# A hybrid decoder trunk on eight cores: the depthwise convolution in eight phases with dense block matrices, and dilated attention with values projected once and one rotary block

## The chip, the cores and the metric

The kernel runs on all eight cores of one Trainium2 chip. Each core holds two of the sixteen sequences and computes them from input to output; nothing is exchanged between cores. The metric is the device time in microseconds (us) of the slowest core, lower is better; the figure for the kernel before is the median of three runs.

## The reference

The trunk has two layers of width 1024 over 2048 positions. Only three lines of the layer matter here: the columns `da_*` and `cv_*` of one input projection go to dilated attention and to a convolution.

```python
for l in range(DEPTH):
    x = x + 0.5 * swiglu_ffn(rms_norm(x, ffn1_norm[l]), ...)
    h = rms_norm(x, mix_norm[l])
    (hg_q, ..., da_q, da_k, da_v, cv_a, cv_g) = jnp.split(h @ w_in[l], ...)
    o_a, o_b = hgrn2_mixer(...), gla_mixer(...)
    o_c = dilated_attention_mixer(da_q, da_k, da_v, cos, sin)
    o_d = conformer_conv_mixer(cv_a, cv_g, conv_w[l], ...)
    x = x + jnp.concatenate([o_a, o_b, o_c, o_d], -1) @ w_out[l]
    x = x + memory_cross_attention(...)
    x = x + 0.5 * swiglu_ffn(rms_norm(x, ffn2_norm[l]), ...)
```

The attention has 4 heads of 64. Each query looks back at 128 keys in steps of 1, 4 and 16 positions, and the three results are mixed by their softmax denominators. The first 16 of a head's 64 dimensions of q and k are rotated: dimension i with i+8, by tables of cosines and sines. The convolution gates `u = a * sigmoid(gate)`, filters each of 256 channels causally with its own 31 taps, normalises over the channels and applies silu.

## The kernel before, in words

Everything is kept with features on the 128 partitions and positions along the free axis, in four position tiles of 512. Two streams of work are written down. The first (`mixer`, line 1030) holds for a sequence and a layer: the norm, keys and values of the memory, attention (`attn_group`, line 1318, once for each pair of heads), the HGRN2 groups, the convolution (`conv_group`, line 1463), the GLA group, and `tail` (line 894) with the output projection and the memory cross-attention. The second holds the feed-forward units (`f_up`, `f_down`): a unit is one position tile through one feed-forward net, 352 matmuls `ps<-FH,FW` and 176 matmuls `ps<-G,FW`, each of 512 columns. There are 32 units in six batches of 4, 4, 8, 8, 4 and 4; `program` (line 679) puts a mixer behind each of the first four, and a mixer runs beside the batch that follows. A mixer needs the whole batch before it, and a unit of the next batch needs the tail's position tile.

Nothing is executed in the order in which it is written. `emit` (line 91) records each operation as a node with its dependencies, and `finalize` (line 150) plays a list scheduler with a table of costs (`_cost`): on TensorE the mixer stream is taken first among nodes that can start within the same quarter of a microsecond, and otherwise whatever can start earliest. The result is one fixed list for each engine and one for SyncE, which issues every DMA in order; `replay` (line 285) issues them, so every instruction has line 292 or 289 in the profile. Weights come from DRAM as bf16 slabs: `FW` (4 buffers) for feed-forward, `WB` (5) for the mixers; on first use a slab is staged as f32 and cast on GpSimd. A DMA takes one of 12 semaphores in turn, and waits for the DMA that had it before. Attention, convolution and their inputs share twelve buffers `BB` of 128x2048 bf16.

Attention before, for each of the two pairs of heads: q and k are each projected twice, with the weights and with weights whose rotated columns are swapped (`swapped`, line 1330), and VectorE combines the two with the tables. k is then multiplied by a mask of each head (`KM`), so that a score matmul contracts over 128 partitions of which 64 are zero. The values are projected anew for each of the three dilations, with the positions gathered in the stationary operand. `front` (line 1392) makes the scores of one block of 128 queries and both heads (4 matmuls, or 2 where there is no previous block) and their exponentials and masks; `back` (line 1410) makes numerators and denominators with 64-column stationary operands. There are 48 such blocks for each pair of heads.

The convolution before builds 31 diagonal 128x128 matrices for each half of the channels on VectorE, and accumulates 31 matmuls of 512 columns, each with the input shifted by one position:

```python
for idx, j in enumerate(order):
    sh = 30 - j
    ...
    E("pe", "matmul", yps[:, lo:TT], DG[cc][:, j, :], self.BB[:, UB[cc], t0 + lo - sh:t0 + TT - sh],
```

## Time and profile before

| | us |
|---|---|
| median of 3 runs (lowest, highest) | 6954.43 (6943.85, 6961.72) |
| the profiled execution, its own time | 6967.75 |
| its span on the slowest core (core 7) | 6966.2 |
| spans of the eight cores | 6921.5 to 6966.2 |
| TensorE (PE) busy | 6554.6 |
| VectorE (DVE) busy | 3275.9 |
| ScalarE (ACT) busy | 3074.8 |
| GpSimd (POOL) busy | 628.7 |

The profile is read from the engine shares down to single stretches of time. Busy time of a group of matmuls contains the tail in which the next one already runs, so what a matmul costs is read from the starts of consecutive groups in the timeline: start of the next group less start of this one, divided by the count. The four mixers run from about 800 to 2050, 2050 to 3210, 3650 to 4930 and 5230 to 6412 us; before, between and after them only feed-forward units run. Letters: PE is TensorE, PEld its weight loads, SP SyncE; `ps` is PSUM, `H` the normed input, `TB` exponentials, `CB` constants.

### The profile page before, as it was taken

Reading aid. Unit: us, or ns where it says so; the run is one execution under the profiler, and the core shown is the slowest. Engines: PE = TensorE matmul, PEld = TensorE weight load, DVE = VectorE, ACT = ScalarE, POOL = GpSimd, SP = SyncE. Lnnn points to the kernel's source line nnn. Section 1 sums busy time; section 2 is a strip of 40 time slices with the busy share of each in tenths; the row PEclk is TensorE's granted clock in tenths of the full one; section 3 lists DMA queues with packets and bytes.
Section 4 is the critical chain, followed back from the end, with each engine's and each line's share of the span. In section 5 each row is a group of like instructions: output and inputs, shape, how many; then the busy total and the mean of one; then the engine's idle time right before and its main releaser. Section 6 shows DMA issues by size and latency. Waiting matters only on the chain.

```text
span 6966.2 us, 94916 instructions; the slowest of 8 cores (6921.5 to 6966.2 us)
## 1 busy us (share of the span) xinstructions
PE 6554.6 (94%) x37584; PEld 3198.6 (46%) x37584; DVE 3275.9 (47%) x5432; ACT 3074.8 (44%) x5434; POOL 628.7 (9%) x679
## 2 busy tenths in 40 slices
PE   5799999998889999999999999999998999999999
PEld 2244555443336544444445544444445544444444
DVE  4233456563345666433334674633434674633333
ACT  3243435553343555434343554543433465543443
POOL 2100101011121032000001010100002110000000
PEclk8899989999999999999999999999999999999999
DMA  7756634247783355565565233465567432355444
GB/s 237 227 168 183 174 93 122 92 125 215 229 256 117 96 177 169 165 214 172 166 191 152 88 112 107 152 216 191 163 195 225 141 118 87 121 182 169 152 146 141
DMA packets 733307, 1122.90 MB, mean 161 GB/s; under 512 B 45344, under 2 KB 447040, under 8 KB 731840
## 3 DMA queue, kind: packets, MB, share of 16 engines
q1 hardware_dynamic: 732864, 1116.82, 51.9%
q8 instruction: 299, 4.90, 0.3%
q14 instruction: 144, 1.18, 0.1%
HBM read 927.84 MB, written 188.81 MB: 160 GB/s over the span
## 4 chain that ended last, share of the span: by engine, by line
PE 82%; DVE 6%; DMA 5%; ACT 3%; issue 3%; POOL 1%; SPq 0%; POOLq 0%; DVEq 0%; ACTq 0%
PE ps L292 82%; DVE H L292 2%; ACT FT L292 2%; DMA WS<-ffn_w_up 1%; DMA BB<-xd 1%; DVE FH L292 1%; DMA FT<-x 1%; DVE XT L292 1%; DMA WS<-ffn_w_down 1%; DVE BB L292 1%; DVE FT L292 1%; ACT TP L292 1%; POOL FW L292 1%; ACT TB L292 0%; DMA FW<-wd_ffn_w_up 0%
## 5 line engine op out<-in xcount | busy, mean ns | idle before, releaser
L292 PE MATMUL ps<-FH,FW 128*128 128x512 bf16 x11264 | 2641.7, 385 | 143.8 <-DVE FT L292 60.2
L292 PEld LDWEIGHTS ps<-FH,FW 128*128 128x128 bf16 x11264 | 1080.7, 99 | 1433.6 <-issue 83.5
L292 PE MATMUL ps<-G,FW 128*128 128x512 bf16 x5632 | 1338.5, 385 | 31.1 <-POOL FW L292 26.3
L292 PE MATMUL ps<-H,WB 128*128 128x512 bf16 (+1 forms) x4992 | 1154.5, 386 | 57.6 <-DVE H L292 39.9
L292 ACT ACTIVATE FT<-ps 128x512 f32<-128x512 f32 x736 | 438.7, 597 | 1397.5 <-PE ps L292 1381.6
L292 DVE TENSOR_TENSOR FT<-ps,FT 128x512 f32<-128x512 f32 x704 | 484.0, 688 | 1052.3 <-ACT FT L292 1028.6
L292 PEld LDWEIGHTS ps<-G,FW 128*128 128x128 bf16 x5632 | 540.1, 99 | 664.0 <-issue 38.8
L292 PEld LDWEIGHTS ps<-H,WB 128*128 128x128 bf16 (+1 forms) x4992 | 484.5, 99 | 661.5 <-issue 55.3
L292 DVE TENSOR_TENSOR G<-ps,FT 128x512 bf16<-128x512 f32 x704 | 485.1, 689 | 368.5 <-PE ps L292 358.5
L292 ACT ACTIVATE FT<-FT,CF 128x512 f32<-128x512 f32 x704 | 507.6, 721 | 18.9
L292 PE MATMUL ps<-BB 128*128 128x128 bf16 (+6 forms) x2704 | 497.6, 309 | 11.7 <-DVE SS L292 7.8
L292 DVE SCALAR_TENSOR_TENSOR XT<-ps,XT 128x512 f32<-128x512 f32 x256 | 175.3, 690 | 679.1 <-PE ps L292 678.3
L292 ACT ACTIVATE TB<-ps 128x512 bf16<-128x512 f32 (+2 forms) x592 | 311.1, 537 | 400.2 <-PE ps L292 396.8
L292 ACT ACTIVATE FT<-FT 128x512 f32<-128x512 f32 x744 | 467.5, 628 | 18.3
L292 POOL CAST FW<-WS 128x1024 bf16<-128x1024 f32 (+2 forms) x304 | 297.6, 983 | 1569.7 <-PE ps L292 963.2
L292 ACT ACTIVATE TB<-BB 128x512 bf16<-128x512 f32 (+1 forms) x288 | 164.2, 599 | 474.3 <-DMA BB<-xd 233.9
L292 PEld LDWEIGHTS ps<-BB 128*128 128x128 bf16 (+1 forms) x2704 | 239.4, 105 | 275.8 <-issue 26.2
L292 POOL CAST WB<-WS 128x1024 bf16<-128x1024 f32 (+1 forms) x130 | 138.7, 1068 | 2344.7 <-PE ps L292 1968.4
L292 PE MATMUL ps<-WB,H 128*128 128x128 bf16 x5120 | 332.9, 223 | 2.2 <-ACT BB L292 2.2
L292 PEld LDWEIGHTS ps<-WB,H 128*128 128x128 bf16 x5120 | 316.8, 112 | 32.3 <-ACT BB L292 3.1
L292 ACT ACTIVATE FTB<-XT 128x512 bf16<-128x512 f32 x320 | 189.9, 622 | 277.4 <-PE ps L292 233.5
L292 DVE TENSOR_TENSOR BB<-ps,BB 128x512 f32<-128x512 f32 x256 | 173.7, 688 | 266.4 <-PE ps L292 250.9
(96 smaller groups left out, 5276.3 us busy)
## 6 DMA issues: line engine op xcount, KB each, us to landing
FW<-wd_ffn_w_up SPq DMA_DIRECT2D x616, 512.0 KB, 3.7
FW<-wd_ffn_w_down SPq DMA_DIRECT2D x448, 352.0 KB, 3.4
WB<-wdm SPq DMA_DIRECT2D x416, 256.0 KB, 3.8
WS<-ffn_w_up SPq DMA_DIRECT2D x176, 512.0 KB, 6.1
BB<-xd SPq DMA_DIRECT2D x128, 512.0 KB, 7.4
wd_ffn_w_up<-FW SPq DMA_DIRECT2D x88, 512.0 KB, 7.0
xd<-XT SPq DMA_DIRECT2D x64, 512.0 KB, 6.0
wdm<-WB SPq DMA_DIRECT2D x128, 256.0 KB, 6.3
```

The lines of the kernel that those rows point to most:

```text
L292: ins = getattr(e, fn[0])(*fn[1], **fn[2])
```

## The change

Two parts of the mixer are rewritten; the feed-forward units, the HGRN2 and GLA groups and the tail stay as they are.

**Convolution.** The gated input is written with positions split by their remainder mod 8 (`p (s m)`), sent to DRAM (`UD`), and read back so that a partition holds one phase and one of 16 channels: 8 phases x 16 channels fill 128 partitions, in 16 channel groups of 256 positions. One group is then 5 matmuls with dense 128x128 matrices, one for each step back of 8 positions, of 256 to 252 columns. GpSimd makes the matrices from a packed table (`cw`); statistics use a mask over 16 channels; the result goes through DRAM again (`OD`) and GpSimd puts the positions back in order.

**Attention.** q and k are projected once, the rotated 16 columns of all 8 (head, q or k) are gathered into one extra weight block and projected once more; the partner is found by `stream_shuffle`, and 8 DMAs put the rotated rows over the unrotated ones. Values are projected once for each pair of heads, written to DRAM (`VD`) and read back in three orders: 1 DMA for dilation 1, 4 for 4, 16 for 16. Scores contract over 64 partitions, the two heads on the two halves and into two PSUM banks; a step of `front` and `back` takes 2 blocks, or 4 at dilation 16, so 20 steps replace 48.

```diff
-            def front(bid):
...
-                for h in range(2):
-                    for kb in kbs:
-                        kn = n - 1 + kb
-                        E("pe", "matmul", s4[:, h, kb, :], self.BB[:, KM[h], tok(r, kn)], self.BB[:, QR, tok(r, n)], start=True, stop=True,
...
+    def attn_all(self, l):
...
+        for cc in range(2):
+            wi, w, wk = self.load_slab("w_in", l, 2320 + cc * 128, 128)
+            for tt in range(NT):
+                pi, ps, pk = self.ps_get()
+                for q4 in range(4):
+                    tb = tt * 4 + q4
+                    for k in range(8):
+                        E("pe", "matmul", ps[:, q4 * 128:(q4 + 1) * 128], self.H[:, k, tb * 128:(tb + 1) * 128], w[:, k, :], start=(k == 0), stop=(k == 7),
...
+            E("sp", "dma_start", out=self.VD[cc].rearrange("(b p) c -> p b c", p=128), in_=vn, reads=self.bbk(VN), writes=[("VD", cc)], dma=True)
...
+            pi, ps, pk = self.proj_fm(RW, rwk, tt)
...
+            E("dve", "stream_shuffle", t1, t0, mask, reads=[t0k], writes=[t1k])
...
+                    E("sp", "dma_start", out=self.BB[h * 64:h * 64 + 16, bufs[cc], :], in_=self.BB[g * 16:(g + 1) * 16, RR, :],
...
+    def attn_cc(self, cc, QR, KR, allq, allk):
...
+        for pi_, d in enumerate((1, 4, 16)):
+            nbs = 16 // d
+            src = self.VD[cc].rearrange("(n i r) c -> i r n c", r=d, i=128)
...
+            for r in range(d):
...
+                E("sp", "dma_start", out=vv[pi_][:, r * nbs:(r + 1) * nbs, :], in_=src[:, r, :, :], reads=[("VD", cc)], writes=[key], dma=True,
...
+            per = 4 if d == 16 else 2
...
+                        E("pe", "matmul", S_[h][1][:, sl_ * 128:(sl_ + 1) * 128], self.BB[p0:p0 + 64, KR, tok(r, n - 1 + kb)], self.BB[p0:p0 + 64, QR, tok(r, n)],
...
     def conv_group(self, l):
...
-                    E("pe", "matmul", yps[:, lo:TT], DG[cc][:, j, :], self.BB[:, UB[cc], t0 + lo - sh:t0 + TT - sh],
...
+            E("sp", "dma_start", out=self.UD[cc * 128:(cc + 1) * 128, :], in_=self.BB[:, UB[cc], :], reads=self.bbk(UB[cc]),
...
+                E("sp", "dma_start", out=uvw[h][sp * CC:(sp + 1) * CC, :, :], in_=udv[sp, :, h * hg:(h + 1) * hg, :], reads=[("UD", h)],
...
+                E("pool", "tensor_tensor", T.rearrange("p (d r c) -> p d r c", d=CD, c=CC), eye,
...
+                for dl in range(CD):
+                    E("pe", "matmul", yps[:, q * CM + dl:(q + 1) * CM], T[:, dl * 128:(dl + 1) * 128], uvw[h][:, g % hg, 0:CM - dl],
...
+                    E("sp", "dma_start", out=odv[sp, :, h * hg:(h + 1) * hg, :], in_=uvw[h][sp * CC:(sp + 1) * CC, :, :], reads=[("UP", h, sp)] + self.bbk(UU[h]),
...
+            E("sp", "dma_start", out=self.BB[:, OP[h], :], in_=self.OD[h * 128:(h + 1) * 128, :], reads=[("OD", h, sp) for sp in range(CP)],
```

`emit` gets a list `after`: a DMA that fills part of a buffer waits for its former users without taking the whole buffer's key.

TensorE's list in the convolution of the third mixer (second layer, first sequence; `H,WB` are the projections, `FH,FW` and `G,FW` feed-forward, `TB,CB` the statistics), before:

```order
L292 MATMUL ps<-H,WB 128x512 x8
L292 MATMUL ps<-BB 128x512 x31
L292 MATMUL ps<-TB,CB 128x512 x2
L292 MATMUL ps<-FH,FW 128x512 x20
L292 MATMUL ps<-BB 128x512 x31
```

and of the change, from the last projections on:

```order
L299 MATMUL ps<-H,WB 128x512 x128
L299 MATMUL ps<-G,FW 128x512 x26
L299 MATMUL ps<-BB 128x256
L299 MATMUL ps<-BB 128x255
L299 MATMUL ps<-BB 128x254
L299 MATMUL ps<-BB 128x253
L299 MATMUL ps<-BB 128x252
L299 MATMUL ps<-FH,FW 128x512 x4
```

A run of 31 matmuls for half the channels and one position tile has become runs of 5 for 16 channels and all positions, and 26 feed-forward matmuls stand between the last projection and the first of them.

TensorE's list in the same mixer's attention (`ps<-BB` scores, `TB,BB` numerators, `TB,CB` denominators), before:

```order
L292 MATMUL ps<-BB 128x128 x4
L292 MATMUL ps<-G,FW 128x512 x7
L292 MATMUL ps<-BB 128x128 x4
L292 MATMUL ps<-WB,H 128x128 x16
L292 MATMUL ps<-TB,BB 64x128 x2
L292 MATMUL ps<-TB,CB 64x128 x2
```

and of the change:

```order
L299 MATMUL ps<-FH,FW 128x512 x4
L299 MATMUL ps<-BB 128x128 x8
L299 MATMUL ps<-FH,FW 128x512 x12
L299 MATMUL ps<-TB,BB 64x128 x2
L299 MATMUL ps<-TB,CB 64x128 x2
```

Scores stand in runs of 8 instead of 4, and the value projections `WB,H` no longer stand among them.

SyncE's list where the same mixer's values go through DRAM, of the change (`WS`, `wdm` are staging of mixer weights; the kernel before has only those and the feed-forward loads here):

```order
L299 DMA vd<-BB 128x16x128
L299 DMA WS<-w_in 128x8x128
L299 DMA wdm<-WB 128x1024
L299 DMA BB<-vd 128x4x128 x4
L299 DMA BB<-vd 128x128 x16
L299 DMA vd<-BB 128x16x128
```

Twenty reads stand right behind the write on which they wait, ahead of the next weight loads.

## Rows read from the trace of the kernel before

**Rows 1.** The page, busy time of each engine (share of the span, instructions).

```profile
PE 6554.6 (94%) x37584; PEld 3198.6 (46%) x37584; DVE 3275.9 (47%) x5432; ACT 3074.8 (44%) x5434; POOL 628.7 (9%) x679
```

**Rows 2.** The page, chain that ended last, by engine.

```profile
PE 82%; DVE 6%; DMA 5%; ACT 3%; issue 3%; POOL 1%; SPq 0%; POOLq 0%; DVEq 0%; ACTq 0%
```

**Rows 3.** Busy time in each mixer's stretch: PE, PEld, DVE, ACT, POOL, clock, DMA, GB/s.

```profile
800.00:2050.00 1250.00, 1164.03 (x7007) 573.38 (x7008) 626.12 (x1079) 553.57 (x1021) 148.75 (x154) 0.95 0.53 155
2050.00:3210.00 1160.00, 1128.71 (x7130) 568.07 (x7129) 616.35 (x1054) 539.35 (x991) 152.28 (x172) 0.99 0.53 163
...
3650.00:4930.00 1280.00, 1259.48 (x7794) 631.12 (x7793) 655.52 (x1128) 600.70 (x1091) 112.93 (x120) 1.00 0.48 148
...
5230.00:6412.00 1182.00, 1131.31 (x7193) 579.08 (x7192) 632.86 (x1096) 561.70 (x1036) 114.72 (x132) 0.98 0.48 148
```

**Rows 4.** The same view, instructions with tile FW alone: PE, PEld, POOL, clock, DMA, GB/s.

```profile
3210.00:3650.00 440.00, 413.65 (x1857) 181.57 (x1856) 0.00 (x0) 0.98 0.54 171
...
5230.00:6412.00 1182.00, 516.41 (x2151) 201.24 (x2149) 67.92 (x72) 0.98 0.48 148
```

**Rows 5.** Groups by form: counts, busy us and mean ns of one, idle before.

```profile
L292 PE MATMUL ps<-H,WB 128*128 128x512 bf16 x4864 | 1124.4, 386 | 57.6 <-DVE H L292 39.9 <-POOL WB L292 14.2 <-DVE TB L292 1.5
L292 PE MATMUL ps<-WB,H 128*128 128x128 bf16 x5120 | 332.9, 223 | 2.2 <-ACT BB L292 2.2
L292 PE MATMUL ps<-BB,WB 128*128 128x256 bf16 x256 | 31.0, 281 | 3.7 <-DVE BB L292 3.7
```

**Rows 6.** Timeline, PE, third mixer: convolution (start us, us, what, count).

```profile
4232.29 6.87 PE L292 MATMUL ps<-BB 128*128 128x512 bf16 x31
4238.99 0.59 PE L292 MATMUL ps<-TB,CB 128*128 128x512 bf16 x2
```

**Rows 7.** Timeline, PE, third mixer: value projections, then scores at dilation 1.

```profile
3867.81 5.75 PE L292 MATMUL ps<-WB,H 128*128 128x128 bf16 x100
3873.40 0.72 PE L292 MATMUL ps<-BB 128*128 128x128 bf16 x10
3873.95 0.22 PE L292 MATMUL ps<-WB,H 128*128 128x128 bf16 x1
```

**Rows 8.** Timeline, PE, third mixer: scores at dilation 4, then at 16.

```profile
3776.05 0.63 PE L292 MATMUL ps<-BB 128*128 128x128 bf16 x4
3776.50 0.63 PE L292 MATMUL ps<-WB,H 128*128 128x128 bf16 x8
...
3928.74 0.63 PE L292 MATMUL ps<-BB 128*128 128x128 bf16 x2
3929.19 1.05 PE L292 MATMUL ps<-FH,FW 128*128 128x512 bf16 x4
```

**Rows 9.** Timeline, PE, first mixer: GLA state matmuls on 64 partitions.

```profile
1509.34 0.29 PE L292 MATMUL ps<-BB 64*128 64x128 bf16 x4
1509.57 0.23 PE L292 MATMUL ps<-BB,D 128*128 128x64 bf16 x2
```

**Rows 10.** Timeline, PE, third mixer: denominators, last before the scores.

```profile
3926.06 0.30 PE L292 MATMUL ps<-TB,BB 128*64 128x128 bf16 x4
3926.17 0.31 PE L292 MATMUL ps<-TB,CB 128*64 128x128 bf16 x4
3926.41 0.64 PE L292 MATMUL ps<-BB 128*128 128x128 bf16 x4
```

**Rows 11.** DMA issues: count, KB each, median us from issue to landing.

```profile
xd<-XT SPq DMA_DIRECT2D x64, 512.0 KB, 6.0
...
WB<-wdm SPq DMA_DIRECT2D x2, 32.0 KB, 2.0
```

**Rows 12.** Waits: who waited for whom, us in total, times, longest.

```profile
ACT TB L292 <- DMA BB<-xd: 233.9, 25, 20.1
...
PE ps L292 <- DVE H L292: 41.0, 18, 5.7
```

**Rows 13.** Groups by form, GpSimd: products with a broadcast, as the new matrices are.

```profile
L292 POOL TENSOR_TENSOR TB<-BB,CF 128x512 bf16<-128x512 bf16 x64 | 70.4, 1102 | 667.7 <-DVE BB L292 375.8 <-PE ps L292 265.5 <-DVE SS L292 21.4
```

More of the change, by code:

```diff
@@ L89, in _dma_us, with emit @@
         return o.shape[0] * _nelem(o) * b / 190e3
-    def emit(self, eng, fn, reads=(), writes=(), signal=True, dma=False):
+    def emit(self, eng, fn, reads=(), writes=(), signal=True, dma=False, after=()):
         self.ninstr += 1
@@ L119, in emit @@
         nid = node.id
+        for r in after:
+            t = self.lastw.get(r)
+            if t is not None and t != nid:
+                node.deps.add(t)
+            for t in self.readers.get(r, ()):
+                if t != nid:
+                    node.deps.add(t)
         for r in reads:
@@ L425, in _pack_params, with _pack_conv @@
         pv[:, b + PV_GLB:b + PV_GLB + 1] = _fm(inp["gla_gate_b"][l], 1)
-        pv[:, b + PV_CVB:b + PV_CVB + 2] = _fm(inp["conv_b"][l], 2)
-        pv[:, b + PV_CVG:b + PV_CVG + 2] = _fm(inp["conv_ln_g"][l], 2)
-        pv[:, b + PV_CVBB:b + PV_CVBB + 2] = _fm(inp["conv_ln_b"][l], 2)
-        cw = np.asarray(inp["conv_w"][l], np.float32)
-        for cc in range(2):
-            pv[:, b + PV_CVW + cc * 31:b + PV_CVW + cc * 31 + 31] = cw[:, cc * 128:(cc + 1) * 128].T
     pv[:, PV_FINAL:PV_FINAL + 8] = _fm(inp["final_norm"], 8)
     return pv
+CP = 8
+CC = 128 // CP
+CG = 256 // CC
+CD = (30 + CP - 1) // CP + 1
+CM = S // CP
+CW_B = CG * CD * CP
+CW_G = CW_B + CG
+CW_BB = CW_G + CG
+CW_NG = CW_BB + CG
+CW_NB = CW_NG + CG
+CW_N = CW_NB + CG
+def _pack_conv(inp):
+    out = np.zeros((DEPTH, 128, CW_N), np.float32)
+    for l in range(DEPTH):
+        w = np.asarray(inp["conv_w"][l], np.float32)
+        b = np.asarray(inp["conv_b"][l], np.float32)
+        g = np.asarray(inp["conv_ln_g"][l], np.float32)
+        bb = np.asarray(inp["conv_ln_b"][l], np.float32)
+        for sp in range(CP):
+            for gi in range(CG):
+                ch = slice(gi * CC, (gi + 1) * CC)
+                rows = slice(sp * CC, (sp + 1) * CC)
+                for dl in range(CD):
+                    for r in range(CP):
+                        lag = CP * dl + r - sp
+                        if 0 <= lag <= 30:
+                            out[l, rows, (gi * CD + dl) * CP + r] = w[30 - lag, ch]
+                out[l, rows, CW_B + gi] = b[ch]
+                out[l, rows, CW_G + gi] = g[ch]
+                out[l, rows, CW_BB + gi] = bb[ch]
+    return out
 WNAMES = ["ffn1_w_up", "ffn1_w_down", "w_in", "w_out", "cross_wq", "cross_wkv", "cross_wo",
@@ new lines, in attn_cc @@
+    def attn_cc(self, cc, QR, KR, allq, allk):
+        E = self.E
+        CB = self.CB
+        V = [self.bbp.get() for _ in range(3)]
+        vv = [self.BB[:, x, :].rearrange("p (b c) -> p b c", c=128) for x in V]
+        vks = []
+        for pi_, d in enumerate((1, 4, 16)):
+            nbs = 16 // d
+            src = self.VD[cc].rearrange("(n i r) c -> i r n c", r=d, i=128)
+            ks = []
+            for r in range(d):
+                key = ("VV", V[pi_], r)
+                E("sp", "dma_start", out=vv[pi_][:, r * nbs:(r + 1) * nbs, :], in_=src[:, r, :, :], reads=[("VD", cc)], writes=[key], dma=True,
+                  after=self.bbk(V[pi_]))
+                ks.append(key)
+            vks.append(ks + self.bbk(V[pi_]))
+        NUMb, _ = self.bbp.get_pair()
+        DENb, _ = self.bbp.get_pair()
@@ L1454, in attn_group @@
+            ng = 16 // per
+            for g in range(ng):
+                front(g)
+                if self.att_lag and g > 0:
+                    back(g - 1)
+                if not self.att_lag:
+                    back(g)
+            if self.att_lag:
+                back(ng - 1)
         for tt in range(NT):
@@ new lines, in conv_group @@
+        odv = self.OD.rearrange("(g c) (s m) -> s c g m", c=CC, s=CP)
+        for h in range(2):
+            for sp in range(CP):
+                E("sp", "dma_start", out=uvw[h][sp * CC:(sp + 1) * CC, :, :], in_=udv[sp, :, h * hg:(h + 1) * hg, :], reads=[("UD", h)],
+                  writes=[("UP", h, sp)], dma=True, after=self.bbk(UU[h]))
+        upk = [[("UP", h, sp) for sp in range(CP)] + self.bbk(UU[h]) for h in range(2)]
+        t_i = self.bbp.get()
+        YB = [self.bbp.get() for _ in range(4)]
@@ new lines, in conv_group @@
+        self.tpp.free(mi)
+        for x in YB + [t_i, cw_i]:
+            self.bbp.free(x)
+        OP = [self.bbp.get(), self.bbp.get()]
+        OD = [self.bbp.get(), self.bbp.get()]
+        for h in range(2):
+            E("sp", "dma_start", out=self.BB[:, OP[h], :], in_=self.OD[h * 128:(h + 1) * 128, :], reads=[("OD", h, sp) for sp in range(CP)],
+              writes=self.bbk(OP[h]), dma=True)
+            E("pool", "tensor_copy", self.BB[:, OD[h], :].rearrange("p (m s) -> p s m", s=CP), self.BB[:, OP[h], :].rearrange("p (s m) -> p s m", s=CP),
+              reads=self.bbk(OP[h]), writes=self.bbk(OD[h]))
@@ L1556, in conv_group @@
+        for x in UU + OP:
             self.bbp.free(x)
```

439 lines of the change are left out of this document (226 added, 213 removed).

## Prediction

> **What bounds the kernel now.** I read the engine shares first, then the chain of waits, then each mixer's stretch. TensorE is busy 94% of the span, VectorE 47%, ScalarE 44%, GpSimd 9% [rows 1], and 82% of the chain that ended last lies on TensorE [rows 2]. A mean over stages can mislead, so the stretches matter: in the four mixers TensorE idles only 86, 31, 21 and 51 us of 1160 to 1280 [rows 3], together 189 us. The reader should see why: whenever the mixer waits for something, the fixed list has put feed-forward matmuls there. Of the 440 us between the second and the third mixer, 414 are feed-forward [rows 4]. So a mixer's latency is mostly covered, and what shortens the kernel is time on TensorE itself. I price matmuls from the starts of consecutive groups, since the busy times of groups contain overlapping tails.
>
> **The change part by part**, over all four mixers; the sum is made against the profiled execution, 6967.75 us, which is 13 us above the median of 6954.43.
>
> *Convolution.* Before: 4 mixers x 4 tiles x 2 halves x 31 = 992 matmuls. 31 of them take 6.70 us, 0.216 each [rows 6], so 214 us. (240 of them, in the first tile, are up to 30 columns shorter; I neglect that.) After: 4 x 16 x 5 = 320 of 252 to 256 columns. The near row gives 31.0 / 256 = 0.121 us with tails [rows 5]; half of 0.216 is 0.108. I take 0.108, as these too stand in rows, hence 35 us. Gain 179, at least 175. The statistics change from 64 matmuls of 512 columns to 128 of 256: nothing.
>
> *q and k.* Before 256 matmuls of 512 columns in each mixer, after 128 for q and k and 32 for the rotary block: 384 fewer. They belong to the 4864 of the projections [rows 5], which run at the convolution's 0.216: gain 83.
>
> *Values.* 768 of 128 columns in each mixer become 256: 2048 fewer of the 5120 [rows 5]. A run of 100 takes 5.59 us, 0.056 each [rows 7]; the whole group gives 332.9 / 5120 = 0.065 with tails. I take the run: gain 115, at most 133. The Trainium skill (TensorE: Matmul & The Clock Gate, section Back-to-back issue gap) states for streams with weight loads about 81 ns at 128 columns and 131 ns at 512; by these, with a 256-column matmul at about 0.1 us as an estimate between them, the three terms would be 98, 50 and 166, and the sum below 63 us smaller. The rows above contradict both figures here, 216 ns against 131 and 56 against 81, so I keep the rows.
>
> *Scores.* Their number stays. For a pair of heads 62 at dilation 1 cost 0.055 [rows 7], 56 at dilation 4 cost 0.1125, 32 at dilation 16 cost 0.225 [rows 8]: 3.4 + 6.3 + 7.2 = 16.9 us, eight times is 135. After, the two heads use 64 partitions each, alternate, and write different banks. Four such matmuls of the GLA group took 0.23 us together, way out included [rows 9]; one after another at 0.056 they would take 0.22 without it. So the halves overlap, and I take half: gain 68. The bounds are 0 (the strided reads do not overlap) and 68.
>
> *Changes between tile shapes.* The denominators follow each other at 0.11 us, but the scores come 0.24 after the last [rows 10]: 0.13 for leaving 64-column tiles, and I estimate as much for entering. 384 blocks x 0.26 = 100 us. After: 160 steps x (0.26 + about 0.2 for the 64-partition scores, an estimate from rows 9, where the way out costs about 0.12) = 75. Gain 25, between -25 and 60.
>
> *GpSimd.* 64 products of 640 elements: 1.1 us for 512 [rows 13], so about 1.4 and 22 us in each mixer, where GpSimd is busy at most 152 of 1160 us [rows 3]. The groups' matmuls need only 9 us and only three matrix buffers exist, so TensorE's list can wait a few us there; this goes with the hand-offs. 32 strided products for the phases, 16 shuffles and the row copies replace 128 products with the tables and 64 head masks; VectorE and ScalarE stay near half busy [rows 3], behind TensorE: nothing.
>
> *Hand-offs through DRAM.* New are, in each mixer, about six places where work waits for a write and then a read: the values of each pair, the rotated rows, both halves of the phases, and the result. Their price lies between 0 (feed-forward covers all) and all of it: 6.0 us for a write and 2.0 for a small read [rows 11] x 24 = 192. The nearest row is the mixer's present reading of x: ScalarE waited 233.9 us for it, and TensorE 41.0 for the norm that follows, 0.175 of it [rows 12]. I take 192 x 0.175 = 34. If the cover is gone, it is 192. The 356 new DMAs also queue on SyncE ahead of feed-forward weights, which have four buffers in advance.
>
> The sum: 179 + 83 + 115 + 68 + 25 = 470 saved, 34 lost; 6967.75 - 436 = 6532, and 13 off for the median: **6518 us**. Next in line on TensorE are the feed-forward matmuls, which nothing changes.
>
> **The rivals.**
>
> *A, the hand-offs show.* The list was laid out by a table of costs; where a DMA lands later than the table says, TensorE stands still although feed-forward work is there, because its list is fixed. All 192 instead of 34: 6676. For it speaks that twenty reads stand directly behind the write they need; against it, that weights handed over in the same way cost the mixers almost nothing today [rows 3].
>
> *B, the heads do not overlap* in the score matmuls, as two strided streams might share what makes dilation 16 four times slower than dilation 1 [rows 7, 8]. 68 lost: 6586. Rows 9 speak against it, but their operands are contiguous.
>
> *C, slower.* SyncE issues in order, and a DMA waits for the one that had its semaphore. In each mixer 42 reads of values, 32 pieces of the convolution and 8 row strips are small. If each held the queue for its 2.0 us [rows 11] with feed-forward weights behind it and TensorE waiting for those, that is 82 x 2.0 x 4 = 656 us: 7174. It decides the sign from 436 / 328 = 1.33 us exposed for each piece. The Trainium skill (DMA: Bandwidth & Descriptors, section Rules for kernel authors) is on this side: it wants many small transfers joined and calls anything under 64 KB mostly overhead. By that rule these pieces cost their full latency; no run here shows whether TensorE waits for it. Against it: twelve can be under way, and the loads need one piece of FW in 16 matmuls x 0.216 = 3.5 us.
>
> *D, the saved time cannot be used.* Beside the first and the last mixer runs a batch of only 4 units, 2112 matmuls; the last mixer's stretch holds 2151 feed-forward matmuls [rows 4], so its cover is used up exactly. If those two mixers keep their length by their own chain of waits, their half of the 470 is idle time instead: 235 lost, 6753. Against it, the mixer's own chain shrinks too: 20 steps of attention for 48, and TensorE was full in those stretches.
>
> **How the numbers follow.** The forecast gets 0.60, B 0.13, A 0.13, D 0.10, C 0.04. The forecast's own range goes from 6431 (values at 0.065, +18; tile shapes at 60, +35; no hand-off shown, +34) to about 6635 (tile shapes at -25, half of the hand-offs' 192 plus a few us on GpSimd). 6430 to 6700 takes in B and A and leaves out D and C, 0.14, and something of the edges. A measurement of this kernel can tell about 0.3%, 21 us, from no change. Faster by more: the forecast, A, B and D, 0.96. Slower by more: 0.03 of C. Within: 0.01, where C is mild.
>
> **What would show it.** TensorE busy near 6554 - 470 = 6085 us and still about 93% of a shorter span. 320 matmuls of 252 to 256 columns with starts 0.11 apart; score matmuls of `64*128` in pairs, with dilation 16 near 0.11 each (B: 0.22). Idle time of TensorE in the four mixers near 189 + 34 us; 350 or more says A or D: waits for `vd`, `ud` or `od` say A, long idle stretches with a feed-forward batch finished early say D. SyncE waiting on small reads while FW buffers stand empty says C. The forecast is wrong if busy time falls by less than 400 us, or if idle time grows by more than 100.

## The result and the profile after

The changed kernel takes 6730.76 us (median; lowest run 6713.40), the kernel before, run beside it, 6949.14: a ratio of 0.9677 with a 95% interval of 0.9646 to 0.9708. It is 218 us faster. Forecast were 436, and 6730.76 lies 31 us above the range. In some executions the four cores of one die show a lower granted clock and a longer time: the ratio is of executions without this, and the experiments below compare the median span of the four cores of a die without it.

First the page after: busy time of TensorE and the other engines, and the chain that ended last (they answer to [rows 1] and [rows 2]).

```profile
PE 6196.7 (92%) x34544; PEld 2912.2 (43%) x34544; DVE 3124.9 (46%) x5186; ACT 3054.1 (45%) x5394; POOL 756.5 (11%) x719
```

```profile
PE 76%; DVE 7%; DMA 6%; ACT 4%; issue 3%; POOL 2%; SPq 1%; POOLq 0%; DVEq 0%; ACTq 0%
```

Busy time of TensorE fell by 358 us, from 6554.6, where 470 were forecast, and the chain, which had been TensorE for 82% of the span, is so for 76%: other engines and DMAs now end some waits. The span shown fell by 230.5 us, from 6966.2 to 6735.7. Next the four mixers' stretches after (columns: window, length, then busy us and count of PE, PEld, DVE, ACT, POOL; granted clock, DMA share, GB/s), as in [rows 3].

```profile
800.00:1960.00 1160.00, 1052.77 (x6175) 491.63 (x6174) 592.95 (x1002) 543.52 (x997) 175.28 (x156) 0.93 0.58 171
1960.00:3110.00 1150.00, 1063.34 (x6395) 506.00 (x6394) 580.79 (x1006) 537.32 (x988) 190.55 (x188) 0.95 0.60 174
3560.00:4790.00 1230.00, 1189.66 (x7125) 565.86 (x7123) 624.34 (x1086) 597.59 (x1086) 141.33 (x128) 0.99 0.53 164
5060.00:6174.00 1114.00, 1023.47 (x6372) 499.50 (x6372) 585.82 (x1025) 547.64 (x1010) 146.50 (x142) 0.97 0.52 160
```

TensorE is idle in them for 107.2, 86.7, 40.3 and 90.5 us, together 324.7; it was 189.

Where did the time go? Charge each matmul the time to the next one's start, less TensorE's idle time, and sum by what it works on. Both columns are of the slowest core of the profiled execution (core 7 before, core 5 after); the 15 us ahead of the first matmul stand under "all other".

| us of TensorE's span | before | after | change | forecast |
|---|---|---|---|---|
| convolution | 213.3 | 38.7 | -174.6 | -179 |
| projections (with q, k, rotary block) | 1082.7 | 1009.7 | -73.0 | -83 |
| values | 302.0 | 176.9 | -125.1 | -115 |
| scores | 144.5 | 90.3 | -54.2 | -68 |
| numerators and denominators (changes of tile shape) | 134.4 | 135.1 | +0.7 | -25 |
| feed-forward, same 16,896 matmuls | 3788.7 | 3839.8 | +51.1 | 0 |
| all other (statistics included) | 904.4 | 921.3 | +16.9 | 0 |
| idle | 396.2 | 523.9 | +127.7 | +34 |
| span | 6966.2 | 6735.7 | -230.5 | -436 |

So the removed work was counted nearly right. The 206 us that are missing are 94 of idle time, 68 in the feed-forward and the other matmuls, which the forecast left as they were, 26 of tile shapes and 14 of scores, and 4 net in the rest.

The rows that answer to [rows 5] (groups by form: count, busy us and mean ns of one, idle before it):

```profile
L299 PE MATMUL ps<-H,WB 128*128 128x512 bf16 x4480 | 1048.6, 390 | 92.7 <-DVE H L299 49.4 <-ACT BB L299 30.6 <-POOL WB L299 3.6
L299 PE MATMUL ps<-WB,H 128*128 128x128 bf16 x3072 | 189.7, 222 | 9.4 <-ACT TP L299 8.7 <-ACT TB L299 0.7
L299 POOL TENSOR_TENSOR BB<-CB,BB 128x640 bf16<-128x640 bf16 x64 | 82.6, 1321 | 99.1 <-PE ps L299 83.1 <-DVE BB L299 15.9
L299 POOL COPY BB<-BB 128x2048 bf16<-128x2048 bf16 x8 | 76.0, 9551 | 100.7 <-DMA BB<-od 100.7
```

A product of the matrices took 1.32 us, where the forecast had 1.4. The last row is new: GpSimd's copy that brings the phases back into order, 9.55 us each. Then TensorE's timeline in the third mixer (start, duration, what, count): a convolution group and, beside the attention, eight score matmuls at dilation 1, 4 and 16, each time with what follows on TensorE.

```profile
4106.23 0.71 PE L299 MATMUL ps<-BB 128*128 128x256 bf16 x5
4106.77 1.03 PE L299 MATMUL ps<-FH,FW 128*128 128x512 bf16 x4
...
3716.00 0.40 PE L299 MATMUL ps<-BB 64*128 64x128 bf16 x8
3716.33 2.76 PE L299 MATMUL ps<-FH,FW 128*128 128x512 bf16 x12
...
3730.23 0.64 PE L299 MATMUL ps<-BB 64*128 64x128 bf16 x8
3730.80 0.25 PE L299 MATMUL ps<-TB,BB 128*64 128x128 bf16 x2
...
3764.30 1.15 PE L299 MATMUL ps<-BB 64*128 64x128 bf16 x8
3765.38 2.76 PE L299 MATMUL ps<-FH,FW 128*128 128x512 bf16 x12
```

Five matmuls of the convolution take 0.54 us from start to next start, 0.108 each, the figure of the forecast. Eight scores take 0.33, 0.57 and 1.08 us: at dilation 16 0.135 each against 0.225 before [rows 8]. The two heads do overlap, as the forecast had it.

**Two stretches of a mixer hold the new idle time.** I cut each mixer into its attention and the "way back", from the last gate matmul of the last HGRN2 group to the first matmul of the mixer's tail, in which the convolution's result returns. Between the two lie HGRN2 and the convolution, behind the way back the tail. First the four attentions after (columns as above), then the same stretch of the fourth mixer before, then the sum of the four before.

```profile
793.00:1036.00 243.00, 236.31 (x1948) 119.58 (x1946) 123.38 (x223) 122.53 (x219) 13.55 (x15) 0.99 0.55 159
1998.00:2228.00 230.00, 216.62 (x1837) 107.26 (x1836) 113.44 (x205) 107.94 (x193) 26.14 (x34) 0.98 0.55 161
3619.00:3872.00 253.00, 248.43 (x1994) 121.47 (x1990) 129.77 (x229) 114.96 (x206) 12.43 (x13) 0.99 0.48 143
5119.00:5352.00 233.00, 201.72 (x1736) 99.84 (x1735) 116.70 (x199) 102.31 (x184) 56.58 (x63) 0.94 0.72 207
```

```profile
5298.00:5543.00 245.00, 244.98 (x2321) 153.79 (x2320) 144.71 (x257) 99.39 (x190) 56.88 (x64) 1.00 0.54 163
...
sum 1042.00, PE 1038.27 PEld 639.68 DVE 570.35 ACT 402.73 POOL 118.46; mean PE 259.57 PEld 159.92 DVE 142.59 ACT 100.68 POOL 29.61
```

Idle in the attentions: 959.00 - 903.09 = 55.9 us, before 1042.00 - 1038.27 = 3.7. The fourth loses 31.3 alone. GpSimd does the same work there before and after (56.88 and 56.58 us: it casts the next feed-forward's weights, and a DMA load precedes each cast), but the stretch in which it stands has 585 fewer matmuls, and DMA went from 0.54 to 0.72. The way back, after and before:

```profile
sum 996.00, PE 893.26 PEld 422.76 DVE 585.05 ACT 519.94 POOL 207.23; mean PE 223.32 PEld 105.69 DVE 146.26 ACT 129.98 POOL 51.81
```

```profile
sum 854.00, PE 821.73 PEld 398.42 DVE 518.85 ACT 460.77 POOL 125.81; mean PE 205.43 PEld 99.60 DVE 129.71 ACT 115.19 POOL 31.45
```

Idle 102.7 us against 32.3. These two places gained 52 and 70, together 123 of the 127.7. By the same cut HGRN2 and the convolution gained 12 (38 against 26), and the tails lost 4 (79 against 83). The shown cores are not special: on the other cores whose matmul records are complete the attentions have 53 to 57 us after and 2 to 4 before, the ways back 100 to 103 and 30 to 33. What ends the waits (us in total, times, longest): TensorE's for cast weights before, TensorE's after, and SyncE's own queue after:

```profile
PE ps L292 <- POOL FW L292: 75.8, 46, 5.1
...
PE ps L299 <- POOL FW L299: 116.6, 77, 10.0
...
SPq L299 <- DMA ud<-BB: 10.0, 4, 3.7
SPq L299 <- DMA vd<-BB: 4.3, 3, 2.9
SPq L299 <- DMA od<-BB: 0.9, 3, 0.3
```

TensorE waits most for cast weights (116.6 us, 75.8 before), not for the small pieces: SyncE stood 15.2 us at the three new buffers. And the timeline of the first mixer's return, all engines:

```profile
1356.95 18.78 POOL L299 COPY BB<-BB 128x2048 bf16<-128x2048 bf16 x2
1356.98 9.71 DVE L299 TENSOR_TENSOR_SCAN TP<-CB,TP 128x512 f32<-128x512 bf16 x1 [1.77 <-ACT TP L299]
1366.73 8.93 DVE L299 TENSOR_TENSOR TP<-TP 128x512 f32<-128x512 f32 x1
...
1377.87 0.61 PE L299 MATMUL ps<-H,WB 128*128 128x512 bf16 x1 [15.97 <-ACT BB L299]
```

A scan that elsewhere takes 1.22 us lasted 9.71, the product behind it (elsewhere 0.69) 8.93: each ends with one of GpSimd's copies, and TensorE then has waited 15.97 us for the result of that chain. In the third mixer an operation of VectorE with one operand in PSUM took its usual time during such a copy (4187.18 to 4196.50):

```profile
4188.43 0.69 DVE L299 TENSOR_TENSOR G<-ps,FT 128x512 bf16<-128x512 f32 x1 [4.16 <-PE ps L299]
```

The Trainium skill (SBUF — State Buffer, section Who interferes with whom) says that a VectorE instruction with two SBUF inputs contends with a GpSimd instruction that reads SBUF, and that the port pair which they share is an exclusive lock. The trace agrees: 9.71 and 8.93 us beside 0.69. It met only the two copies of the first mixer; during the other six no VectorE operation with both inputs in SBUF started. In the second mixer casts of weights stand behind the copies instead, and TensorE's longest wait for a cast, 10.0 us, lies there:

```profile
2553.78 9.71 POOL L299 COPY BB<-BB 128x2048 bf16<-128x2048 bf16 x1
2563.09 1.71 POOL L299 CAST FW<-WS 128x768 bf16<-128x768 f32 x2
...
2564.19 1.89 PE L299 MATMUL ps<-G,FW 128*128 128x512 bf16 x4 [10.03 <-POOL FW L299]
```

### The profile page after: what moved, and what is told of

Read it like the earlier page. It is cut to its first block, busy times and chain, and to the rows that moved or that the text cites. A ratio compares the mean times of both kernels' runs of the same rounds, so it can differ in the third digit from the quotient of the medians.

```text
span 6735.7 us, 89328 instructions; the slowest of 8 cores (6653.7 to 6735.7 us)
## 1 busy us (share of the span) xinstructions
PE 6196.7 (92%) x34544; PEld 2912.2 (43%) x34544; DVE 3124.9 (46%) x5186; ACT 3054.1 (45%) x5394; POOL 756.5 (11%) x719
## 4 chain that ended last, share of the span: by engine, by line
PE 76%; DVE 7%; DMA 6%; ACT 4%; issue 3%; POOL 2%; SPq 1%; POOLq 0%; DVEq 0%; ACTq 0%
PE ps L299 76%; DVE H L299 2%; ACT FT L299 2%; DVE BB L299 1%; DMA WS<-ffn_w_up 1%; POOL BB L299 1%; SPq L299 1%; DVE FH L299 1%; DMA WS<-ffn_w_down 1%; POOL FW L299 1%; ACT TP L299 1%; DVE XT L299 1%; DMA FW<-wd_ffn_w_down 1%; DMA FT<-x 1%; DVE FT L299 1%
## 5 line engine op out<-in xcount | busy, mean ns | idle before, releaser
L299 PE MATMUL ps<-H,WB 128*128 128x512 bf16 (+1 forms) x4608 | 1079.4, 390 | 95.1 <-DVE H L299 49.4
L299 PEld LDWEIGHTS ps<-H,WB 128*128 128x128 bf16 (+1 forms) x4608 | 451.1, 100 | 662.9 <-issue 80.1
L299 ACT ACTIVATE TB<-BB 128x512 bf16<-128x512 f32 (+1 forms) x352 | 200.0, 602 | 553.4 <-DVE BB L299 272.5
L299 ACT ACTIVATE TB<-ps 128x512 bf16<-128x512 f32 (+2 forms) x528 | 284.6, 579 | 252.3 <-PE ps L299 250.6
L299 DVE TENSOR_TENSOR BB<-ps,BB 128x512 f32<-128x512 f32 x288 | 195.6, 688 | 318.5 <-PE ps L299 290.8
L299 POOL TENSOR_TENSOR TB<-BB,CF 128x256 bf16<-128x256 bf16 (+1 forms) x192 | 153.7, 807 | 1392.7 <-DVE BB L299 708.8
L299 PE MATMUL ps<-TB,CB 128*64 128x128 bf16 (+2 forms) x1808 | 261.8, 268 | 46.5 <-ACT TB L299 42.6
L299 PE MATMUL ps<-BB,WB 128*128 128x512 bf16 (+1 forms) x1280 | 280.2, 371 | 13.5 <-DVE BB L299 6.6
L299 ACT ACTIVATE BB<-ps 128x512 bf16<-128x512 f32 (+2 forms) x256 | 148.6, 593 | 291.8 <-PE ps L299 259.1
```

The source lines that it names most:

```text
L299: ins = getattr(e, fn[0])(*fn[1], **fn[2])
```

## The experiments

The kernels are compared by one level in us: the median span of the four cores of a die at the usual clock, taken over all such dies. By it the kernel before has 6926 to 6934 beside the experiments, the changed kernel 6688 in its own runs and 6685 as control (E8, the changed kernel again beside E5 to E7). The recorded expectations go by the slowest core, so their 6731 for the changed kernel is 6685 here. A ratio to the kernel before stands where there is one. Idle time in the two stretches, attention and way back, is of one core of the profiled execution (core 1 in most), with 55.9 and 102.7 us for the changed kernel, 56.5 and 103.1 for the control, and 3.7 and 32.3 before.

**E1 and E2: each part alone.** The other part is put back as it was before.

```diff
 E1: attn_all of the kernel before, conv_group of the changed one
 E2: attn_all of the changed kernel, the convolution of the one before
```

> The convolution of the change alone, with the attention of the kernel before; nothing is left out. The changed kernel is 218 us faster than the kernel before (6731 against 6949), where its TensorE work shrank by 409 us outside the feed-forward matmuls. Theory 1, the hand-offs of the convolution (its reads and writes through DRAM and the GpSimd copy that puts the positions back) take most of what was lost: TensorE saves the convolution's 176 us, and loses about 65 us of standing still and 25 us of lower clock, so about 6860 (gain 60 to 110). Theory 2, the saved time cannot be used in the first and last mixer: with only part of the work removed the cover is still there, so the part alone gains nearly all it saves, about 6800 (gain 140 to 180), and both parts together gain much less than the sum of their gains.

> The attention of the change alone, with the convolution of the kernel before; nothing is left out. TensorE's savings by the trace of the changed kernel: q and k 73, values 125, scores 53, together 251 us. Theory 1 (the loss is the convolution's): about 6730 (gain 190 to 240), and the two parts' gains add up to the whole within 50 us. Theory 2 (the cover is used up): about 6715 (gain 220 to 250), and with the convolution alone the sum of the gains is 380 or more, far above the 218 of both.

E1: 6865 (ratio 0.9909, 0.9880 to 0.9938), 67 us gained where its terms were about 175, as theory 1 had it; idle 3.0 and 96.9. E2: 6759, a gain of 173, below what either theory expected; idle 51.4 and 35.1. 67 + 173 = 240, and both together gave 6926 - 6685 = 241 in the control. The two losses are separate, each in the stretch of its own part, and rival D falls: if a mixer had a length of its own that neither part alone could reduce, the gains would not add.

**E3: the way back's copy on ScalarE, in four pieces.**

```diff
-E("pool", "tensor_copy", <OD as p s m>, <OP as p s m>)
+for tt in range(NT):
+    E("act", "activation", <512 columns of OD as p s m>, <of OP>, AF.Copy)
```

> The changed kernel with one edit: the copy that puts the positions of the convolution back in order runs on ScalarE in four pieces instead of once on GpSimd (9.55 us each, 8 of them); nothing is left out. Theory 1, the copy holds up VectorE and the casts and products queued behind it on GpSimd, and TensorE behind those: the gaps of 16, 10 and three of 4 to 5 us of TensorE at the copies go, with some clock: about 6680 (30 to 70 us below the changed kernel's 6731). Theory 2, the copy is beside other work: 6731 within 15.

6682 (ratio 0.9655, 0.9631 to 0.9678): no gain to be told from the control, where theory 1 had 30 to 70; idle 61.2 and 96.0. The timeline of the second mixer shows why: four pieces take 9.29 us, and TensorE now waits for ScalarE.

```profile
2501.74 9.29 ACT L299 ACTIVATE BB<-BB 128x512 bf16<-128x512 bf16 x4
2511.71 3.60 PE L299 MATMUL ps<-H,WB 128*128 128x512 bf16 x8 [8.62 <-ACT BB L299]
```

So it was not GpSimd alone: the copy is as long on ScalarE, and the wait only moved.

**E4 and E9: the list's prices corrected, on the changed kernel and on the one before.** The order of the work comes from a table of costs. Nothing else is changed.

```diff
+if op == "tensor_tensor":
+    return 0.05 + n * 0.002
+if op == "tensor_copy" and n == 2048:
+    return 9.6
...
-free[e] = st + 0.1
+free[e] = st + 0.4
```

> The changed kernel with the list scheduler's prices corrected by its trace: a GpSimd product 0.05 us + 2 ns an element, the reorder copy 9.6 us, a DMA issue 0.4 us of SyncE instead of 0.1; the same instructions in another order; nothing is left out. Theory A, the fixed list does not fit the real times, and TensorE stands still although feed-forward work is there: the list places feed-forward work at the hand-offs, TensorE's idle time falls from 524 to about 440 us: about 6650. Theory D, no work is left to place there: 6731 within 20.

> The kernel before with the same corrected prices in its list scheduler as in the run with corrected prices of the changed kernel (a GpSimd product 0.05 us + 2 ns an element, a DMA issue 0.4 us of SyncE); same instructions, another order; nothing is left out. There the changed kernel gained about 50 us. Theory A, the misfit of the list is what the change brought (new products, new copies, many small DMAs): the kernel before gains less than 15 us. Rival, the list was as wrong before, and the correction is a gain of its own: the kernel before gains 35 us or more, and the misfit explains nothing of the missing gain.

E4: 6637, 48 below the control, way back 74.2; TensorE's idle time in all fell to 492 to 514 us (control 525 to 550), less than half of the fall that was expected. E9: 6908 (0.9961, 0.9945 to 0.9977), 19 below its own, between the two theories. The difference, about 30 of the 48, is put down to the change, an estimate: its new operations stood in the list at prices far from what they take (the 9.55 us copy at about 2). Which of the three prices did it was not separated.

**E5: the copy in another form in each mixer.** It reads with a stride and writes contiguously, or as before.

```diff
+form = (("dve", "write strided"), ("dve", "read strided"),
+        ("act", "read strided"), ("pool", "read strided"))[mixer]
```

> The changed kernel with the reorder copy in another form in each mixer, four pieces of 512 elements for each half: first mixer VectorE with the write strided (8 elements apart, as now on GpSimd), second VectorE with the write contiguous and the read strided, third ScalarE with the write contiguous, fourth GpSimd with the write contiguous; nothing is left out. In the run with the copy on ScalarE and the write strided a piece took 2.32 us (9.29 for 4). Theory 1, the strided write makes it slow, on whatever engine: about 2.3 us in the first mixer, 0.6 or less in the second and third, 1 or less in the fourth. Theory 2, an element apart costs the same on the read side: over 2 us in all four. Time of the whole: 6675 to 6715.

6654, 31 below the control. The timeline's rows, first to fourth mixer:

```profile
1375.89 4.73 DVE L299 COPY BB<-BB 128x512 bf16<-128x512 bf16 x4
...
2518.65 2.10 DVE L299 COPY BB<-BB 128x512 bf16<-128x512 bf16 x4
...
4112.10 4.00 ACT L299 ACTIVATE BB<-BB 128x512 bf16<-128x512 bf16 x4
...
5567.60 9.47 POOL L299 COPY BB<-BB 128x512 bf16<-128x512 bf16 x8
```

The form with the strided write costs about twice the form with the strided read on each engine: 4.73 against 2.10 us for four pieces on VectorE (the other four pieces there took 6.34 and 3.26), 9.29 (E3) against 4.00 on ScalarE, and 9.55 for a whole copy against 9.47 / 2 = 4.7 on GpSimd. On VectorE a written-strided piece is 1.2 to 1.6 us, not the 2.3 expected. The two forms differ in more than the side: the strided write steps by 8 elements, the strided read by 256, so the runs do not tell the side from the step.

**E6: no way back.** The output stays in phases.

```diff
-odv writes, OP reads, the copy OP -> OD; return OD
+return UU
```

> The changed kernel without the convolution's way back: its result is not written to DRAM, read back and put in order of position; the output projection takes the tiles as they are, phases on the partitions. This leaves the reordering out. Theory 1, the way back (16 writes, 2 reads, 2 copies of 9.5 us in each mixer) is what TensorE waits for between the gate matmul of the last group and the tail: its idle time there, 101 us over the four mixers against 32 before, falls to about 40, and the time by 60 to 90 us, to about 6650. Theory 2, it is VectorE's and ScalarE's work on the convolution's result, which comes in one burst: idle time there stays above 85 and the time within 25 us of the changed kernel.

6624, 61 below the control; the way back's idle time falls from 103.1 to 55.7, where about 40 was expected, and the attentions' stays (53.7). That is 47 of the 70 us new in this stretch; E13 below shows where most of the rest lies.

```profile
sum 899.00, PE 843.34 PEld 402.39 DVE 551.37 ACT 508.04 POOL 131.55; mean PE 210.83 PEld 100.60 DVE 137.84 ACT 127.01 POOL 32.89
```

**E7 and E13: less staging of feed-forward weights.** In E7 layer 1's second network uses weights that layer 0 has left in bf16 in DRAM, so the fourth mixer casts none; in E13 all later networks use the first one's.

```diff
-load_pair(wup, l, j)
+load_pair(wup, 0 if pre == "ffn2" else l, j)      (E7)
+load_pair("ffn1_w_up", 0, j)                      (E13; load_down likewise)
```

> The changed kernel with the feed-forward weights of the second net of layer 1 taken from layer 0's bf16 copies: it leaves out loading and casting that net's own f32 weights, which falls into the fourth mixer's attention (88 + 64 casts). Theory 1, in the fourth mixer's attention TensorE waits for the casts of feed-forward weights, since less attention work stands between the loads: idle time there falls from 31 to 5 us or less, and elsewhere stays. Theory 2, it waits for the values and the rotated rows that go through DRAM: idle time there stays above 20. Time: about 6640 by theory 1 (the staging also slows other places), 6690 by theory 2, against 6731.

> The changed kernel with all feed-forward units taking the first net's bf16 weights: it leaves out loading and casting the f32 weights of the three later nets. TensorE stands still 56 to 59 us in the four attentions (3 before the change); with one net's staging left out the fourth mixer's share fell from 32 to 13.5. Theory 1, staging is behind all of it: 15 us or less in the four attentions. Theory 2, the rest is the values and rotated rows on their way through DRAM: 30 us or more. The time is about 6560 either way, since staging is left out in other stretches too, and is not the point.

E7: 6657, 28 below the control; the attentions' idle time is 41.8 (fourth mixer: 15.4, from 32.5, between the two theories). E13: 6531, and these four attentions:

```profile
sum 980.00, PE 948.71 PEld 471.41 DVE 499.91 ACT 477.60 POOL 26.23; mean PE 237.18 PEld 117.85 DVE 124.98 ACT 119.40 POOL 6.56
```

31.3 us idle, 25 less than the control: the staging, load and cast together, is about half of the 52 that the attentions gained. It is part of the way back's loss too, which falls from 103.1 to 82.0. Nearly all of that is in the second mixer, first in the control, then in E13:

```profile
2488.00:2723.00 235.00, 200.93 (x1254) 96.38 (x1253) 139.15 (x232) 120.87 (x224) 59.22 (x47) 0.95 0.55 171
...
2515.00:2756.00 241.00, 232.96 (x1413) 110.91 (x1413) 146.67 (x253) 132.84 (x247) 36.59 (x18) 0.98 0.46 139
```

34.1 us idle against 8.0. With E6 that makes 47 + 21 of the 70. E13 saves more elsewhere, since staging was paid in other stretches as well; its level is no measure of this term.

**E14: the attention's hand-offs left out.**

```diff
-src = self.VD[cc]    (written in this mixer)
+src = self.V0[cc]    (written in the first mixer)
-dma_start rotated rows of RR into the pair's buffers
```

> The changed kernel with the attention's hand-offs left out: the 8 transfers of rotated rows are gone (no rotation of q and k), and in the later three mixers the values are read from what the first mixer wrote, so that no read waits for its write. Theory 1 (staging): TensorE still stands still 45 us or more in the four attentions, time within 25 us of the changed kernel. Theory 2 (the hand-offs): 30 us or less there, and 30 to 50 us less time.

Idle 37.9 and 91.3: another part of the attentions' loss, 18.6 us less than the control's 56.5, between the two theories. The level is 6658 on cores 0 to 3 (granted clock 0.967 to 0.972), 27 below the control; cores 4 to 7 of the same execution, at 0.960 to 0.963, have 6690.

**E15: E6, E13 and E14 together.** This asks whether the two stretches are explained.

> All three leavings-out together: no later staging, no hand-offs in attention, no way back of the convolution. If nothing else stands behind the new idle time, TensorE stands still at most 12 us in the four attentions and about 56 us between the gate matmuls and the tails (as without the way back alone).

6423, and TensorE's granted clock is back at 0.977 to 0.983. The attentions and the ways back:

```profile
sum 944.00, PE 930.44 PEld 465.97 DVE 495.24 ACT 472.13 POOL 26.89; mean PE 232.61 PEld 116.49 DVE 123.81 ACT 118.03 POOL 6.72
```

```profile
sum 911.00, PE 877.58 PEld 425.26 DVE 570.38 ACT 521.29 POOL 102.97; mean PE 219.40 PEld 106.31 DVE 142.59 ACT 130.32 POOL 25.74
```

13.6 and 33.4 us idle, nearly the 3.7 and 32.3 of before. The way back is far below the 56 expected, since the staging's part goes as well. Ten us of the attention stay unexplained.

**E10, E11, E12, E16: a better version, and two that change its list.** E10 is E4 with the copy on VectorE, reading with the stride; E16 is E10 again. E11 puts the convolution directly behind the attention. E12 lets DMAs land 0.8 us later in the list's table, nearer to their measured latency.

```diff
 E10: E4 and
+for tt in range(NT):
+    E("dve", "tensor_copy", <512 columns of OD as p m s>, <of OP as p m s>)
 E11: E10 and
+od = self.conv_group(l)    (directly behind oc = self.attn_all(l))
 E12: E10 and
-t0 = max(st + 1.2, dma_free); n.finish = max(st + n.dur, dma_free + 0.8)
+t0 = max(st + 2.0, dma_free); n.finish = max(st + n.dur, dma_free + 1.6)
```

> The changed kernel with both edits that gained: corrected prices in the list, and the reorder copy on VectorE in four pieces with the write contiguous (0.55 us a piece); nothing is left out. If the copy's length and the list's ignorance of it are the same loss, the two gains (about 50 and 30) overlap: 55 us below the changed kernel, about 6665; if they are separate: 75 or more, about 6645.

> The kernel with corrected prices and the contiguous copy, and the convolution written ahead of the HGRN2 groups instead of behind them, so that its way back lies beside 500 us of other mixer work; nothing is left out. Theory 1, what is left of TensorE's standing still between the last group's gate and the tail (56 us without any way back, 32 before) comes from the convolution's place just ahead of the tail: idle time there falls below 45 and the kernel gains 20 us or more on the one with both edits. Theory 2, the loss is work that ScalarE and VectorE have to do in any place: it moves to the place where the convolution now lies, gain under 10.

> The kernel with corrected prices and the contiguous copy, and the scheduler's DMAs landing 0.8 us later (2.0 us before the data moves and 1.6 behind it, for 1.2 and 0.8); nothing is left out. Theory A, reads that stand directly behind the write they need still arrive later than the list believes (a read of the convolution's result lands after 5.6 us, where the list has 4.8): 10 to 30 us less. Rival: within 10, since TensorE waits at those places for ScalarE and VectorE and not for a DMA.

> The kernel with corrected prices and the contiguous copy on VectorE once more, for its ratio to the kernel before: its undisturbed cores stood at 6588 to 6624 us, so 6620 to 6635 for the slowest core, 0.954 of the kernel before.

E10: 6607 (lowest run 6625.34), 78 below the control, near the sum of E4's 48 and E5's 31. Idle 50.0 and 63.7. E16 gave 6622, 63 below, so how far the two gains add is known to some 15 us; its slowest cores (6662.89 and 6667.75) lie above the 6620 to 6635 expected. It is the best version that computes everything, about 310 us below the kernel before; no interval was taken.

E11: 6679, 72 slower than E10, where neither theory had it slower. The way back itself shrank to 25.6, but over HGRN2 and convolution together (E11, then E10) idle time rose from 32.0 to 78.5:

```profile
sum 1237.00, PE 1158.52 PEld 575.23 DVE 852.81 ACT 737.53 POOL 251.55; mean PE 289.63 PEld 143.81 DVE 213.20 ACT 184.38 POOL 62.89
```

```profile
sum 1096.00, PE 1063.97 PEld 535.96 DVE 719.08 ACT 653.29 POOL 237.57; mean PE 265.99 PEld 133.99 DVE 179.77 ACT 163.32 POOL 59.39
```

The loss moved with the convolution. E12: 6700 (0.9694, 0.9666 to 0.9722), 93 slower than E10, with 65.1 and 80.3 idle; here too both theories missed. A landing time nearer to the measured one made the list worse; how, these runs do not show.

## Why the prediction was right and wrong

*What bounds the kernel, and the sign:* right. TensorE's work bounded it, and removing matmuls made it faster, by half of what was forecast. The terms of removed work came out; the terms for what shows once that work is gone did not.

*Convolution, q and k, values:* right. 174.6 of 179, 73.0 of 83, 125.1 of 115. These are 373 of 377 us. By the page of the Trainium skill that the forecast set aside (TensorE: Matmul & The Clock Gate, section Back-to-back issue gap: about 81 ns at 128 columns, 131 at 512) they would have been 63 us smaller; the sums stand with the rows.

*Scores:* right in kind, sized too well. I took half of the old time for all; eight of them cost 0.33, 0.57 and 1.08 us, where half of the old is 0.22, 0.45 and 0.90. Each run of 64 rows has 0.1 to 0.2 us of its own. 54 of 68 came.

*Changes between tile shapes:* this term failed, 0.7 us lost for 25 saved, and mostly by its count. It had one change for each of 384 blocks before and one for each of 160 steps after. In the trace the attention's numerators and denominators stand in 203 runs before and 190 after, since the list had already joined blocks. This run of the kernel before, in the third mixer, holds 24 of them, three blocks:

```profile
3770.14 0.31 PE L292 MATMUL ps<-TB,BB 128*64 128x128 bf16 x4
...
3770.97 0.40 PE L292 MATMUL ps<-BB 128*128 128x128 bf16 x4
```

New are the scores' runs of 64 rows, some 160; their way in shows in the feed-forward matmul ahead of them:

```profile
3697.53 1.47 PE L299 MATMUL ps<-G,FW 128*128 128x512 bf16 x6
3698.93 0.40 PE L299 MATMUL ps<-BB 64*128 64x128 bf16 x8
```

Six starts take 1.40 us where 6 x 0.216 are 1.30, about 0.10 more. So hardly a change of the old kind went, and those of the new kind were added.

*Hand-offs, "34 lost":* the step that failed most. Idle time grew by 127.7. The term scaled the present wait behind the reading of x (0.175 of it), and so took the cover by feed-forward work to be as large after the change as before. It was not. In the attention, the removed matmuls had themselves been the cover for staging the feed-forward's weights, in stretches where TensorE was at 244.98 of 245 us before; with them gone the staging shows (E7, E13: 25 of 52 us), beside it the hand-offs (E14: 19), and ten us stay unexplained. In the way back it is the return of the result with its copies (E6: 47 of 70), and the staging again (E13: 21). The sentence "next in line on TensorE are the feed-forward matmuls, which nothing changes" missed that their weights were next in line. TensorE's waits for cast weights in the fourth mixer's attention, of the changed kernel, where the rotated rows (`DMA BB<-BB`) made it wait once, for 3.7 us:

```profile
PE ps L299 <- POOL FW L299: 22.6, 16, 3.8
```

*GpSimd, VectorE and ScalarE, "stay near half busy [rows 3], behind TensorE: nothing":* failed. The eight reorder copies, which stand among the changes, have no term at all. They take 9.55 us each; two of them held back VectorE's work on two inputs in SBUF for as long, others had casts of weights queued behind them, and the list had them at about 2. Leaving the way back out is worth 61 us (E6), another form of the copy and right prices 63 to 78 (E16, E10). The share of busy time said nothing here: GpSimd is busy for 11% of the span.

*The clock,* which had no term. The 68 us are 51 in the same feed-forward matmuls and 17 in the others. About 10 of the 51 are the way into 64 rows; the core shown had a granted clock of 0.956, before 0.971. Not all of that is the change's. A stretch of the second mixer on this core, core 5, and then on core 1 of the same execution:

```profile
2571.00:2731.00 160.00, 154.63 (x855) 68.39 (x854) 89.44 (x151) 76.60 (x144) 30.69 (x30) 0.81 0.53 152
...
2571.00:2731.00 160.00, 154.64 (x836) 69.73 (x835) 97.29 (x162) 90.63 (x163) 14.03 (x14) 1.00 0.47 153
```

Equally busy, they have 0.81 and 1.00. Only cores 4 and 5 have such stretches after, and cores 6 and 7 before. On the six others the granted clock is 0.962 to 0.969 after and 0.974 to 0.977 before, and where their matmul records are complete the feed-forward still takes 41 us more on average (3817 against 3776). In E15, where most of the new idle time is gone, it takes 3776 again, at a clock of 0.977 to 0.983. So a lower clock and more idle time came together over the runs; that the one causes the other was argued, not tried alone.

*The rivals.* A came nearest in size (192 for the hand-offs; idle time grew by 128) and has a part of the cause: the attention's hand-offs are 19 us (E14), and the way back through DRAM with its copies 47 (E6). The rest is staging, which A does not name, and SyncE stood only 15 us at `vd`, `ud` and `od`. B falls, as the heads overlap. C falls by the sign, and SyncE's 15 us are far from its 656. D falls by E1 + E2 and by the tails, which lost 4 us of idle time. By its own test the forecast was wrong on both counts: busy time fell by 358, less than 400, and idle time grew by 128, more than 100.

## What to carry to other kernels

Work that is removed from the bounding engine was also the cover of something: before it is counted as saved, list what runs beside it in that stretch (here weight staging on DMA and GpSimd at 57 us of 245) and ask whether it still fits. An operation on an engine that is busy 11% of the time is not free if it is long, strided, or mispriced in the list that orders the work; look for its duration and for what it blocks, and correct the list's prices in the same change. Count changes between tile shapes in the trace and not in the program, since the list joins and splits runs. Where two parts are changed at once, one run of each part alone tells at once whether their losses are separate.

## What the runs showed of the hardware that was not expected

A reorder copy that wrote with a step of 8 elements took about twice the time of one that read with a step of 256, on all three engines (4.73 and 2.10 us on VectorE, 9.29 and 4.00 on ScalarE, 9.55 and 4.7 on GpSimd for 128x2048 in bf16); side and step were not tried apart. GpSimd's copy lengthened a VectorE operation with two inputs in SBUF from 1.22 to 9.71 us, while one with an operand in PSUM kept its 0.69 us. Two cores ran 160 us at a granted clock of 0.81 while as busy as a core at 1.00. And a run of 64-row matmuls costs about 0.1 us on its way in, charged to the matmul ahead of it.
